# Attention inner loop: skewed DVE order, one product for both weights, and the clamp of the exponentials on POOL

## The diff under test

The clamp of both exponentials becomes one in-place operation on POOL over the unit's 2 x 2 x 512 columns; DVE's first operation then only adds 1. e0 and e1 lie in one tile of six buffers, t is written over e1, and the two weights are one product, with ab broadcast over the groups. The order on DVE in an iteration is: weights, output, keep (f) of one unit, pair (p) of the unit before it, second (t) of the first. ScalarE's sticks and logarithms, and PE's sums, run two units later against the scores than before, the values too. POOL issues the loads of the sample keys and of the merge's weights after its 41st clamp.

```diff
-        e0 = [sb(es2, f"e0_{i}", [128, 2, 512], BF16) for i in range(4)]
-        e1 = [sb(es2, f"e1_{i}", [128, 2, 512], BF16) for i in range(2)]
+        ee = [sb(es2, f"ee{i}", [128, 2, 2, 512], BF16) for i in range(6)]
...
         def act_scores(n, g):
             lo = first_column(n)
             A.wait_ge(p_z.h, p_z.at((n, g)))
...
+            if n >= 6:
+                A.wait_ge(v_w.h, v_w.at(n - 6))
+            A.activation(out=ee[n % 6][:, g, :, lo:512], in_=ZZ[:, g, :, lo:512], func=AF.Exp).then_inc(a_e.h, a_e.up((n, g)))
...
-        def dve_first(n):
+        def pool_bound(n):
             lo = first_column(n)
-            V.wait_ge(a_e.h, a_e.at((n, 0)))
-            V.tensor_scalar(out=fb[n % 2][:, :, lo:512], in0=e0[n % 4][:, :, lo:512], scalar1=CLAMP, scalar2=1.0,
-                            op0=ALU.min, op1=ALU.add).then_inc(v_f.h, v_f.up(n))
+            e = ee[n % 6]
+            G.wait_ge(a_e.h, a_e.at((n, 1)))
+            G.tensor_scalar(out=e[:, :, :, lo:512], in0=e[:, :, :, lo:512], scalar1=CLAMP, scalar2=None,
+                            op0=ALU.min).then_inc(g_c.h, g_c.up(n))
+
+        def dve_keep(n):
+            lo = first_column(n)
+            V.wait_ge(g_c.h, g_c.at(n))
+            if n >= 2:
+                V.wait_ge(v_t.h, v_t.at(n - 2))
+            V.tensor_scalar(out=fb[n % 2][:, :, lo:512], in0=ee[n % 6][:, 0, :, lo:512], scalar1=1.0, scalar2=None,
+                            op0=ALU.add).then_inc(v_f.h, v_f.up(n))
+
+        def dve_second(n):
+
+            lo = first_column(n)
+            e = ee[n % 6]
+            V.wait_ge(v_f.h, v_f.at(n))
+            V.tensor_tensor(out=e[:, 1, :, lo:512], in0=fb[n % 2][:, :, lo:512], in1=e[:, 1, :, lo:512],
+                            op=ALU.mult).then_inc(v_t.h, v_t.up(n))
 
         def dve_pair(n):
+
             lo = first_column(n)
-            V.wait_ge(a_e.h, a_e.at((n, 1)))
-            V.tensor_scalar(out=e1[n % 2][:, :, lo:512], in0=e1[n % 2][:, :, lo:512], scalar1=CLAMP, scalar2=None,
-                            op0=ALU.min).then_inc(v_c.h, v_c.up(n))
-            V.wait_ge(v_f.h, v_f.at(n))
-            V.wait_ge(v_c.h, v_c.at(n))
-            V.tensor_tensor(out=t1[n % 3][:, :, lo:512], in0=fb[n % 2][:, :, lo:512], in1=e1[n % 2][:, :, lo:512],
-                            op=ALU.mult).then_inc(v_t.h, v_t.up(n))
+            e = ee[n % 6]
             if n >= 2:
                 V.wait_ge(a_l.h, a_l.at(n - 2))
             V.wait_ge(v_t.h, v_t.at(n))
-            V.tensor_tensor(out=pp[n % 2][:, :, lo:512], in0=t1[n % 3][:, :, lo:512], in1=e0[n % 4][:, :, lo:512],
+            V.tensor_tensor(out=pp[n % 2][:, :, lo:512], in0=e[:, 1, :, lo:512], in1=e[:, 0, :, lo:512],
                             op=ALU.add).then_inc(v_p.h, v_p.up(n))
...
-            V.tensor_tensor(out=w0[n % 2][:, :, lo:512], in0=e0[n % 4][:, :, lo:512], in1=ab[n % 2][:, :, lo:512],
-                            op=ALU.mult).then_inc(v_w.h, v_w.up((n, 0)))
-            V.tensor_tensor(out=w1[n % 2][:, :, lo:512], in0=t1[n % 3][:, :, lo:512], in1=ab[n % 2][:, :, lo:512],
-                            op=ALU.mult).then_inc(v_w.h, v_w.up((n, 1)))
+            stick = ab[n % 2][:, :, lo:512].unsqueeze(1).broadcast_to([128, 2, 2, 512 - lo])
+            V.tensor_tensor(out=ww[n % 2][:, :, :, lo:512], in0=ee[n % 6][:, :, :, lo:512], in1=stick, op=ALU.mult).then_inc(
+                v_w.h, v_w.up(n))
...
         def act_attention():
-            for n in range(NU + 2):
+            for n in range(NU + 5):
                 if n < NU:
                     act_scores(n, 0)
                     act_scores(n, 1)
+                if 0 <= n - 4 < NU:
+                    act_sticks(n - 4)
+                if 0 <= n - 3 < NU:
+                    act_logs(n - 3)
+
+        def dve_attention():
+            for n in range(NU + 5 + 1):
+                if 0 <= n - 4 < NU:
+                    dve_weights(n - 4)
+                if 0 <= n - 5 < NU:
+                    dve_output(n - 5)
+                if 0 <= n - 1 < NU:
+                    dve_keep(n - 1)
                 if 0 <= n - 2 < NU:
-                    act_sticks(n - 2)
+                    dve_pair(n - 2)
                 if 0 <= n - 1 < NU:
-                    act_logs(n - 1)
...
+                    dve_second(n - 1)
+
+        def pool_attention():
+            for n in range(NU):
+                pool_bound(n)
+                if n == 40:
+                    pool_sample_keys()
+                    pool_merge_inputs()
```

More of the change, by code:

```diff
@@ L780, in program @@
         cvb = sb(es2, "cvb", [128, 2, 4, 2, 512], BF16)
-        e0 = [sb(es2, f"e0_{i}", [128, 2, 512], BF16) for i in range(4)]
-        e1 = [sb(es2, f"e1_{i}", [128, 2, 512], BF16) for i in range(2)]
+        ee = [sb(es2, f"ee{i}", [128, 2, 2, 512], BF16) for i in range(6)]
         fb = [sb(es2, f"fb{i}", [128, 2, 512], BF16) for i in range(2)]
-        t1 = [sb(es2, f"t1_{i}", [128, 2, 512], BF16) for i in range(3)]
         pp = [sb(es2, f"pp{i}", [128, 2, 512], BF16) for i in range(2)]
@@ L787, in program @@
         ab = [sb(es2, f"ab{i}", [128, 2, 512], BF16) for i in range(2)]
-        w0 = [sb(es2, f"w0_{i}", [128, 2, 512], BF16) for i in range(2)]
-        w1 = [sb(es2, f"w1_{i}", [128, 2, 512], BF16) for i in range(2)]
+        ww = [sb(es2, f"ww{i}", [128, 2, 2, 512], BF16) for i in range(2)]
         d_kv = [signal(f"d_kv{i}") for i in range(NKV)]
@@ L800, in program @@
         v_f = signal("v_f")
-        v_c = signal("v_c")
+        g_c = signal("g_c")
         v_t = signal("v_t")
@@ L957, in pe_values @@
             lo = first_column(n)
-            T.wait_ge(v_w.h, v_w.at((n, 1)))
+            T.wait_ge(v_w.h, v_w.at(n))
             if is_first(n) and r:
                 T.wait_ge(v_ot.h, v_ot.at(r - 1))
-            for g, w in ((0, w0), (1, w1)):
+            for g in range(2):
                 if runs[r] == "sample":
@@ L970, in pe_values @@
                                 v = (vnew[:, s, g, h * 64:(h + 1) * 64] if t == 4 else cvb[:, s, t, g, h * 64:(h + 1) * 64])
-                                ins = T.matmul(OB[h2 * 64:h2 * 64 + 64, q0:q0 + 64], lhsT=v, rhs=w[n % 2][:, h2, q0:q0 + 64],
+                                ins = T.matmul(OB[h2 * 64:h2 * 64 + 64, q0:q0 + 64], lhsT=v, rhs=ww[n % 2][:, g, h2, q0:q0 + 64],
                                                start=t == 4 and g == 0 and q0 == 0, stop=t == 0 and g == 1,
@@ L978, in pe_values @@
                         ins = T.matmul(OB[h2 * 64:h2 * 64 + 64, lo:512], lhsT=kv[l % NKV][:, 1, v0:v0 + 64],
-                                       rhs=w[n % 2][:, h2, lo:512], start=is_first(n) and g == 0, stop=is_last(n) and g == 1,
+                                       rhs=ww[n % 2][:, g, h2, lo:512], start=is_first(n) and g == 0, stop=is_last(n) and g == 1,
                                        skip_group_check=True)
@@ L1008, in act_sticks @@
             if n >= 2:
-                A.wait_ge(v_w.h, v_w.at((n - 2, 1)))
+                A.wait_ge(v_w.h, v_w.at(n - 2))
             A.activation(out=ab[n % 2][:, :, lo:512], in_=XX[:, :, lo:512], func=AF.Exp).then_inc(a_x.h, a_x.up(n))
-        def dve_first(n):
+        def pool_bound(n):
             lo = first_column(n)
-            V.wait_ge(a_e.h, a_e.at((n, 0)))
-            V.tensor_scalar(out=fb[n % 2][:, :, lo:512], in0=e0[n % 4][:, :, lo:512], scalar1=CLAMP, scalar2=1.0,
-                            op0=ALU.min, op1=ALU.add).then_inc(v_f.h, v_f.up(n))
+            e = ee[n % 6]
[15 more added lines that the diff above has]
+                            op=ALU.mult).then_inc(v_t.h, v_t.up(n))
         def dve_pair(n):
             lo = first_column(n)
-            V.wait_ge(a_e.h, a_e.at((n, 1)))
-            V.tensor_scalar(out=e1[n % 2][:, :, lo:512], in0=e1[n % 2][:, :, lo:512], scalar1=CLAMP, scalar2=None,
-                            op0=ALU.min).then_inc(v_c.h, v_c.up(n))
-            V.wait_ge(v_f.h, v_f.at(n))
-            V.wait_ge(v_c.h, v_c.at(n))
-            V.tensor_tensor(out=t1[n % 3][:, :, lo:512], in0=fb[n % 2][:, :, lo:512], in1=e1[n % 2][:, :, lo:512],
-                            op=ALU.mult).then_inc(v_t.h, v_t.up(n))
+            e = ee[n % 6]
             if n >= 2:
@@ L1057, in pe_attention @@
         def pe_attention():
-            for n in range(-1, NU + 3):
-                if 0 <= n - 2 < NU:
-                    pe_sums(n - 2)
+            for n in range(-1, NU + 6):
+                if 0 <= n - 4 < NU:
+                    pe_sums(n - 4)
                 if n + 1 < NU:
                     pe_scores(n + 1, 0)
-                if 0 <= n - 3 < NU:
-                    pe_values(n - 3)
+                if 0 <= n - 5 < NU:
+                    pe_values(n - 5)
                 if n + 1 < NU:
                     pe_scores(n + 1, 1)
-                if 0 <= n - 2 < NU:
-                    pe_rest(n - 2)
+                if 0 <= n - 4 < NU:
+                    pe_rest(n - 4)
```

(19 more changed lines are left out.)

## The program it belongs to

```python
def _sb_block(q, k, v, q_pos, k_pos):
    z = jnp.einsum("bqhd,bkhd->bhqk", q, k).astype(jnp.float32) * (HEAD_DIM ** -0.5)
    causal = k_pos[None, :] < q_pos[:, None]
    log_keep = jnp.where(causal, jax.nn.log_sigmoid(-z), 0.0)
    rev = lax.cumsum(log_keep, axis=3, reverse=True)
    after = jnp.concatenate([rev[..., 1:], jnp.zeros_like(rev[..., :1])], axis=-1)
    w = jnp.where(causal, jnp.exp(jax.nn.log_sigmoid(z) + after), 0.0)
    return jnp.einsum("bhqk,bkhd->bqhd", w.astype(v.dtype), v)
```

## Baseline

| | |
|---|---|
| time, median of 3 runs | 2636.35 us (2635.93 to 2638.07) |
| profiled execution: time | 2640.03 us |
| profiled execution: span of its slowest core | 2638.7 us |
| spans of the 8 cores | 2629.3 to 2638.7 us |
| granted TensorE clock of the 8 cores | 0.926 to 0.937 |
| busy in the span: PE | 2023.1 us (77%) |
| busy in the span: DVE | 1865.7 us (71%) |
| busy in the span: ACT (ScalarE) | 1755.5 us (67%) |
| busy in the span: POOL | 365.3 us (14%) |
| score exponentials (L994), 650 operations | 617.2 us busy |
| weights w0 and w1 (L1038, L1040), 325 operations each | 197.2 and 196.8 us busy |
| clamps (L1015, L1021), 325 operations each | 123.6 and 125.7 us busy |

### Profiler output for the unedited kernel

How to read it: one execution, slowest core, us unless ns; L and a number is a source line. 1 busy time by engine, 2 the same in 40 slices (tenths; PEclk the granted TensorE clock), 3 DMA queues, 4 the chain that set the end, 5 groups by cost and what they waited for, 6 DMA issues and landing times.

```text
span 2638.7 us, 41489 instructions; the slowest of 8 cores (2629.3 to 2638.7 us)
## 1 busy us (share of the span) xinstructions
PE 2023.1 (77%) x11117; PEld 847.6 (32%) x11298; DVE 1865.7 (71%) x3134; ACT 1755.5 (67%) x2445; POOL 365.3 (14%) x398
## 2 busy tenths in 40 slices
PE   2899888887475766667766766667998599999993
PEld 1444444443121222212221221213444244444441
DVE  1599999998685888898889889895445703434355
ACT  1588888886686999999999999995224442111132
POOL 4122222222100000000000000000110033333321
PEclk8899999998687999999999999998999899999996
DMA  8343333323119111111111111101843432332226
GB/s 158 110 120 120 97 100 112 113 88 53 41 48 184 45 41 41 37 41 37 41 41 36 37 41 37 41 25 33 100 37 100 159 54 36 47 47 33 33 73 183
DMA packets 133761, 185.99 MB, mean 70 GB/s; under 512 B 56608, under 2 KB 91424, under 8 KB 131488
## 3 DMA queue, kind: packets, MB, share of 16 engines
q1 hardware_dynamic: 85936, 148.46, 19.5%
q0 software_dynamic: 47600, 34.87, 10.5%
HBM read 169.91 MB, written 48.26 MB: 83 GB/s over the span
## 4 chain that ended last, share of the span: by engine, by line
PE 33%; ACT 21%; DVE 20%; issue 16%; DMA 6%; SPq 1%; POOL 1%; DVEq 1%; ACTq 1%; POOLq 0%
ACT sb_e L994 11%; PE big L1357 8%; PE big L1370 8%; DVE sb_uc L563 5%; PE big L1208 4%; ACT sb_lb L1002 3%; DMA y_own<-sb_xty 3%; ACT sb_ab L1010 2%; PE big L923 2%; DVE sb_rr L657 2%; DVE sb_t L1025 2%; DMA sb_W<-w_in 2%; PE big L355 1%; PE pe L355 1%; DVE sb_uc L559 1%
## 5 line engine op out<-in xcount | busy, mean ns | idle before, releaser
L994 ACT ACTIVATE sb_e<-big 128x1024 bf16<-128x1024 f32 (+3 forms) x650 | 617.2, 1100 | 79.0 <-PE big L928 70.9
L1436 DVE TENSOR_TENSOR sb_facc<-sb_facc,big 128x512 f32<-128x512 f32 x238 | 161.9, 687 | 291.5 <-PE big L1370 291.3
L1002 ACT ACTIVATE sb_lb<-sb_pp 128x1024 bf16<-128x1024 bf16 (+3 forms) x325 | 367.8, 1132 | 0.3 <-DVE sb_pp L1030 0.3
L1010 ACT ACTIVATE sb_ab<-big 128x1024 bf16<-128x1024 f32 (+3 forms) x325 | 355.3, 1093 | 15.1 <-PE big L939 6.5
L923 PE MATMUL big<-sb_QT_all,sb_kv 64*128 64x512 bf16 (+3 forms) x1280 | 248.8, 381 | 132.0 <-ACT sb_e L994 81.4
L1394 ACT ACTIVATE sb_rl<-big 128x512 f32<-128x512 f32 (+1 forms) x160 | 84.8, 533 | 331.3 <-PE big L1357 321.0
L978 PE MATMUL po<-sb_w,sb_kv 128*64 128x512 bf16 (+3 forms) x1280 | 188.9, 373 | 80.1 <-DVE sb_OT_all L1054 40.0
L939 PE MATMUL big<-sb_lb,sb_ntri 128*128 128x512 bf16 (+3 forms) x621 | 179.1, 369 | 90.7 <-ACT sb_lb L1002 87.6
L1025 DVE TENSOR_TENSOR sb_t<-sb_fb,sb_e 128x1024 bf16<-128x1024 bf16 (+3 forms) x325 | 199.4, 614 | 35.6 <-DVE sb_e L1021 2.3
L1030 DVE TENSOR_TENSOR sb_pp<-sb_t,sb_e 128x1024 bf16<-128x1024 bf16 (+3 forms) x325 | 199.3, 613 | 34.1 <-DVE sb_t L1025 0.5
L951 PE MATMUL big<-sb_lb,sb_nutri 128*128 128x512 bf16 (+3 forms) x585 | 166.5, 365 | 73.1 <-ACT sb_ab L1010 71.4
(11 more groups left out here) (176 smaller groups left out, 3260.1 us busy)
## 6 DMA issues: line engine op xcount, KB each, us to landing
sb_kv<-KV_d SPq DMA_DIRECT2D x160, 256.0 KB, 2.6
sb_xT<-xT SPq DMA_DIRECT2D x16, 2048.0 KB, 11.7
KV_d<-sb_kvc SPq DMA_DIRECT2D x32, 512.0 KB, 4.0
X_d<-sb_x1s SPq DMA_DIRECT2D x17, 512.0 KB, 3.8
sb_xty<-X_d SPq DMA_DIRECT2D x17, 512.0 KB, 4.3
sb_xt<-xown SPq DMA_DIRECT2D x16, 512.0 KB, 4.8
y_own<-sb_xty SPq DMA_DIRECT2D x16, 512.0 KB, 5.1
sb_W<-w_in POOLq DMA_DIRECT2D x40, 128.0 KB, 29.0
```

What stands on the lines that cost most here:

```text
L994: A.activation(out=dst[:, :, lo:512], in_=ZZ[:, g, :, lo:512], func=AF.Exp).then_inc(a_e.h, a_e.up((n, g)))
L1002: A.activation(out=lb[n % 2][:, :, lo:512], in_=pp[n % 2][:, :, lo:512], func=AF.Ln, bias=1.0).then_inc(a_l.h, a_l.up(n))
L1010: A.activation(out=ab[n % 2][:, :, lo:512], in_=XX[:, :, lo:512], func=AF.Exp).then_inc(a_x.h, a_x.up(n))
```

## On the chip

New time over old: 1.2797, so slower.

| | before | after |
|---|---|---|
| time, median of 3 runs | 2636.35 us | 3394.33 us |
| ratio, 95% interval | | 1.2797 (1.2668 to 1.2925) |
| span of the slowest core in the profiled execution | 2638.7 us | 3393.0 us |
| attention stage, core 0, first to last weight product | 698 to 1818 us | 700 to 2534 us |
| POOL busy | 365.3 us | 1885.2 us |

The kernel became 28% slower. On core 0 the attention stage grew by 714 us, from 1120 to 1834 us, and the whole span by 710 us, from 2638.7 to 3348.4 us: all of the loss lies in that stage.

What follows compares the result with a forecast made beforehand. POOL and DVE, excluding each other, were to replace ScalarE's 3.66 us per full unit with 3.03 + 2.1 = 5.1 us. Full units' 330 us and partial units' 20 us on 2636 gave about 2985; predicted 2980 us (2860 to 3100).

Steps and rivals of the forecast that it cites:

- the clamp's duration: Attention stage, POOL: the added clamp of 2048 columns takes 2.1 us, estimated from a cast of 1024 columns at 1.0 to 1.16 us.
- adding POOL's time to DVE's: Attention stage: POOL and DVE exclude each other, so 3.03 + 2.1 = 5.1 us per full unit, 1.45 us above 3.66.
- DVE's own part: Attention stage, DVE in a full unit after the change: 0.42 + 2 x 0.69 + 1.23 = 3.03 us.
- full exclusion: POOL and DVE never run side by side; three DVE operations took 3.05 us with a cast, 2.46 us without.
- the cast that began just where a DVE product ended: Sign taken for exclusion: a cast began at 308.66 us, just where the DVE product of 307.44 us ended.
- my 0.2: Attention stage, 96 partial units: each goes from 2.8 to about 3.0 us, 20 us in all.
- my rule of plain addition: Attention stage: DVE's 3.03 us and POOL's whole clamp, 2.1 us, are added to 5.1 us per full unit.
- The deeper skew: Attention stage: it cannot hide the 1.45 us per full unit above 3.66, which is work, not waiting.
- DVE's relief: Attention stage: DVE was not the bound, so relieving it gains at most the few per cent of ScalarE's idle time.
- the rival way in the forecast: Attention stage: POOL runs beside DVE's bf16 operations, ScalarE stays bound, skew takes a third of 81 us idle; 2610 us; 7 in 100.

## Review

### Why the prediction was wrong

**The outcome.** Forecast were 2980 us (2860 to 3100); measured were 3394.33 us, ratio 1.2797. The direction was right, the loss was 758 us instead of 344 us. The main cause is the length of the clamp on POOL. A clamp of 2048 columns takes 5.35 us there with nothing beside it, where a full unit used to take 3.66 us in all. POOL is busy with clamps for 1519.5 us; the whole attention stage took 1120 us before and takes 1834 us now, so of the 714 us about 400 are the clamps' length. Another 304 us are POOL's pauses. They come from a ring of waits: POOL's clamp keeps DVE out, DVE's p ends late, ScalarE takes its logarithm late and the next exponentials after it, and POOL waits for those.

With both clamps back on DVE and all else of the change kept, the ratio was 0.9926; with 1024 instead of 2048 columns on POOL it was 1.0055. With the clamp cut into four pieces DVE's products of 1024 columns ran at their full speed again and POOL never paused, but its pieces took 6.40 us per unit, and the kernel took 3384.69 us: a POOL step of that length is enough for such a loss, though DVE is hardly kept out.

**The step that failed: the clamp's duration.** I estimated 2.1 us from POOL's cast, 1.0 to 1.16 us for 1024 columns, and took a clamp to run at a cast's pace. It runs at 2.53 ns per column, a copy of the same tile at about 1 (1.9 to 2.1 us for 2048). The trace before warned of it. The line of POOL's TENSOR_SCALAR of 512 columns, a multiplication and an addition in f32, in its groups over the whole span:

```profile
L536 POOL TENSOR_SCALAR sb_gy<-sb_gy 128x512 f32<-128x512 f32 x17 | 14.5, 853 | 3.0 <-POOL sb_gy L534 3.0
```

That is 1.7 ns per column against 1.1 for the cast, and would have given 3.4 us for the clamp, still too little. The operation, not only the number of columns, has to match the row that prices it.

**The step that half held: adding POOL's time to DVE's.** The forecast was 3.03 us of DVE and the whole clamp, one after the other. DVE's own part was right: its product over both groups took 1.21 us, forecast 1.23. Exclusion is real: a POOL clamp of 1024 columns on a tile that nobody reads, and that nobody waits for, took the kernel from a ratio of 0.9926 to 1.0297. But it is not the whole instruction. A DVE product lost 3.42 us to a clamp of 5.4 us, 0.84 us to one of 2.9 to 3.3 us and 1.69 us to a copy of 2.1 us; beside pieces of 1.6 us two of the three products lost nothing, and the weights' product 0.41 us. When single operations were run side by side, a clamp of 5.35 us took 3.3 us from DVE's two-input products and 5.0 us from its one-input clamps. The Trainium skill, in "SBUF — State Buffer", "Who interferes with whom", says that a DVE instruction with two SBUF inputs contends with a GpSimd instruction that reads SBUF, through the shared read interface alone, and one in a 2-port mode for the shared pair of a read and a write port; the two sizes, 3.3 and 5.0 us, fit that distinction and do not prove it. The page's "Summary: rules for kernel authors" has the second of the two blocked until the first finishes, in both cases; for products the runs show less, and the measurement decides.

The rows that the forecast took for full exclusion showed the smaller size already: three DVE operations took 3.05 us beside a cast of 1.16 us, which began 0.37 us before them, and 2.46 us without it, 0.59 us more. And the cast that began just where a DVE product ended shows nothing by its start: it stood behind a POOL copy of 12 columns. That copy took 0.2 us at its shortest and 1.06 us here, beside the product, so it is the better sign.

```profile
307.65 1.06 POOL L527 COPY sb_ub<-sb_ub 128x12 f32<-128x12 f32 x1 [5.42 <-ACT sb_kvc L426]
```

**What a full unit became.** Per pair of units: 2 x 3.03 us of DVE, 2.57 + 0.59 + 3.42 us kept out (weights, addition, p) and 0.89 us of waiting before the weights, less about 0.6 us by which neighbouring instructions overlap: 12.9 us, 6.45 us per unit. The 229 full units are thus 229 x (6.45 - 3.66) = 639 us of the 714 us by which the stage grew; the 96 partial units have the rest, 0.8 us each instead of my 0.2. Had I had 5.35 us and kept my rule of plain addition, the sum would have been 3.03 + 5.35 = 8.4 us per full unit and about 3700 us with the full units' loss alone, too slow: the errors partly cancelled, by luck. With a copy in the clamp's place, the duration that I had forecast, the kernel took 2818.42 us and not 2980: a copy of 2 us took 1.69 us from DVE, and only 0.80 us where it began in a pause that DVE has anyway.

**The steps that held.** The deeper skew does not hide POOL's work, for it is work and not latency. And DVE's relief is worth little while ScalarE is the bound: without the clamp on POOL the rest of the change gained 0.7%, of the about 1% that the rival way in the forecast allowed it.

**The range.** Its upper end assumed that the duration was known within a few tenths. The estimate rested on another operation, and the range should have gone as far as the dearer row would put it.

**What stays open.** In the changed kernel two bounds lie close, per pair of full units: POOL's two clamps (10.84 us) and the ring of waits, which adds 2.06 us of pause, together 12.9 us. How much of the loss would remain with DVE not kept out and the clamp still in one piece was not measured; the four pieces cost more in sum (6.40 us) than one clamp. Nor does a run show why a product gets through before the clamp ends.

### What to carry to other kernels

Price an operation that moves to POOL by a row of the same operation on POOL, or measure it alone, and compare that with the slot of the engine that bounds the stage: past the slot, no skew and no buffer helps. Then ask what DVE does meanwhile, since even a POOL result that nobody uses takes time from DVE; two-input products lose less than fast one-input operations. An engine relieved beside the bound gives back almost nothing, here 0.7%.

### What the runs showed of the hardware

- A POOL clamp took 1.48, 2.76 and 5.35 us for 512, 1024 and 2048 bf16 columns with nothing beside it; a copy of 2048 took 1.9 to 2.1 us beside DVE.
- What a POOL clamp takes from a DVE product is not proportional to its size: 0.84 us for 1024 columns, 3.42 us for 2048. Four clamps of 512 took 0.68 us together, all of it from the addition (0.27 us) and the weights' product (0.41 us), though POOL was busy without a break.
- TensorE's granted clock was lower in the longer stage: 0.92 of full speed with PE 68% busy before (1120 us), 0.64 with PE 55% busy after. The busy share alone does not order them: the clock was 0.77 at 70% with the copy and 0.58 at 61% with the four pieces. Full speed and half of it are the two levels, 2.4 and 1.2 GHz, so it spent a good part of the stage at the lower one. The matrix products with the values took 478 instead of 373 ns each over all shapes. PE is not the bound, but part of the 0.89 us that DVE waits before the weights may come from it; no run tells.

The windows of the attention stage, before (core 0) and after (core 5): length, busy us of PE, weight loads, DVE, ACT, POOL, then granted clock, DMA share, GB/s.

```profile
698.00:1818.00 1120.00, 765.18 (x4310) 234.54 (x4368) 961.00 (x1951) 1038.60 (x1288) 9.67 (x12) 0.92 0.19 47
```

```profile
700.00:2520.00 1820.00, 1003.75 (x4230) 246.96 (x4230) 1669.09 (x1298) 1048.01 (x1286) 1518.75 (x334) 0.64 0.11 29
```
